# Normalised tiles transposed by DMA instead of by TensorE, and scaled in place by VectorE, in a two-layer hybrid backbone

### What is the reference?

```python
def rms_norm(x, g):
    xf = x.astype(jnp.float32)
    y = xf * lax.rsqrt(jnp.mean(xf * xf, axis=-1, keepdims=True) + EPS)
    return (y * g.astype(jnp.float32)).astype(x.dtype)
...
    for l in range(DEPTH):
        update_ctx = l < DEPTH - 1
        ...
        h = rms_norm(x, g_pre_mix[l]) * (1.0 + sc1) + sh1
        hc = rms_norm(ctx, g_pre_mix[l]) * (1.0 + sc1c) + sh1c
        y, yc = token_mixer(h, hc, w_in[l], sink[l], w_conf_dw[l], b_conf_dw[l], conf_ln_g[l],
                            conf_ln_b[l], w_sc_dw[l], g_group[l], w_out[l], cos, sin, update_ctx)
        x = x + gt1 * rms_norm(y, g_post_mix[l])
        h = rms_norm(x, g_pre_ffn[l]) * (1.0 + sc2) + sh2
        x = x + gt2 * rms_norm(conv_ffn(h, w_up[l], w_ffn_dw[l], w_down[l]), g_post_ffn[l])
        if update_ctx:
            ctx = ctx + gt1c * rms_norm(yc, g_post_mix[l])
            hc = rms_norm(ctx, g_pre_ffn[l]) * (1.0 + sc2c) + sh2c
            ctx = ctx + gt2c * rms_norm(conv_ffn(hc, w_up[l], w_ffn_dw[l], w_down[l]), g_post_ffn[l])
```

### What does the change do?

For every group but the first three of layer 0's "pre" stage (groups 4, 0 and 1), SyncE issues one transposing DMA for each normalised tile, from XN straight into the tile's 128 columns of all eight row blocks of HT. Before it, SyncE waits until the earlier readers of those columns are done. VectorE then applies scale and shift to HT in place, one instruction for each row block of a group. A buffer XN is free once its own DMA has landed, not once the whole group has been transposed.

```diff
--- before.py
+++ after.py
@@ -167,9 +167,15 @@
         "short": 0.186, "tail": -0.098, "late": -0.409, "next": 0.027, "up": 0.343, "gated": 0.639}
 
 
+def crossed(gid):
+
+
+    return gid[0:2] != (0, "pre") or gid[2] in (2, 3)
+
+
 def packed(gid):
 
-    return (2 if gid[2] < 4 else 4) if gid[0:2] == (0, "pre") else 1
+    return 2 if gid[2] < 4 else 4
 
 
 def bank_end(gid, k):
@@ -178,13 +184,13 @@
 
 def ht_name(gid, k):
 
-    if gid[1] == "tail":
-        return "hd" if k % 2 else "ht"
     return "hd" if packed(gid) > 1 and k // packed(gid) % 2 else "ht"
 
 
 def hts_of(gid):
 
+    if crossed(gid):
+        return [("ha", gid, 7)]
     ks = {}
     for k in range(8):
         ks[ht_name(gid, k)] = k
@@ -363,9 +369,9 @@
         for i in items:
             yield from load(i, x0, key + (i,))
 
-    def norm(u, t, src, gid):
+    def norm(u, t, src, gid, i):
         yield "ACT", [src, hold("xn", t)]
-        xn_free = take("xn", t, "tr", gid, 7)
+        xn_free = take("xn", t, *(("xt%d" % t, u) if crossed(gid) else ("tr", gid, 7)))
         step("sq", ("ACT", 1.14, ("sq", u)), u=u, t=t, src=src, xn_free=xn_free)
         yield "DVE", [("sq", u)]
         step("ms", ("DVE", 0.11, ("ms", u)), u=u, t=t)
@@ -373,8 +379,25 @@
         step("rstd", ("POOL", 0.53, ("rstd", u)), u=u, t=t)
         yield "DVE", [("rstd", u)]
         step("xn", ("DVE", 0.67, ("xn", u)), u=u, t=t)
+        if crossed(gid):
+            yield "SP", [("xn", u)] + clear_of(gid)
+            step("xt", ("SP", 0.1, ("xt%d" % t, u), 2.5), u=u, t=t, i=i, clear=clear_of(gid))
+
+    def clear_of(gid):
+        l, stage, g = gid
+        if stage == "tail":
+            return [ends["pj_done", l, len(PASSES) - 1]]
+        return [("up", l - 1, 0 if g in (0, 1) else 1, NFF - 1)] if l else []
+
+    def affine(gid, group, us, which):
+        for k in range(8):
+            yield "DVE", [("xt%d" % (i % 4), u) for u, i in zip(us, group)] + [("ab", gid[0], which)]
+            step("ha", ("DVE", 0.06 + len(group) * 128 / 3840, ("ha", gid, k)), gid=gid, k=k, tiles=group, us=us, which=which)
 
     def transposes(gid, group, us, which, banks, rank=0.0):
+        if crossed(gid):
+            yield from affine(gid, group, us, which)
+            return
         per = packed(gid)
         for k in range(8):
             f_free = None
@@ -403,7 +426,7 @@
                 u = tile_of[(l, "pre", i)]
                 us.append(u)
                 slots[u % 3] = [("xn", u)]
-                spawn(norm(u, t, ("x_ld%d" % (u % 3), u), gid))
+                spawn(norm(u, t, ("x_ld%d" % (u % 3), u), gid, i))
             spawn(transposes(gid, GROUPS[g], us, 0, (0, 1, 2, 3) if g == 0 else banks), -0.1)
 
     def win_loads(l):
@@ -727,7 +750,7 @@
 
     def finish(l, u, i, w, yb, final, y, t1, t, gid):
         if gid is not None:
-            spawn(norm(u, t, ("res", u, 1), gid), RANK["norm"])
+            spawn(norm(u, t, ("res", u, 1), gid, i), RANK["norm"])
         yield from post(l, u, i, w, yb, final, y, t1, gid is not None)
 
     def tail(l, nT):
@@ -848,7 +871,7 @@
                     yield from load(8, False, (l, "again", 8))
                     v = tile_of[(l, "again", 8)]
                     slots[v % 3] = [("xn", v)]
-                    spawn(norm(v, 0, ("x_ld%d" % (v % 3), v), gid))
+                    spawn(norm(v, 0, ("x_ld%d" % (v % 3), v), gid, 8))
                     us[g].append((8, v))
                 if len(us[g]) == len(GROUPS[g]):
                     spawn(transposes(gid, GROUPS[g], [v for _, v in sorted(us[g])], 0, (6, 7)))
@@ -924,7 +947,7 @@
         yield from gates(1, l, [])
 
     def gates_next(l):
-        yield "SP", [("ht", (l, "pre", g), 7) for g in (2, 3, 4)]
+        yield "SP", [e for g in (2, 3, 4) for e in hts_of((l, "pre", g))]
         yield from gates(0, l, [])
 
     spawn(program())
@@ -1541,6 +1564,17 @@
                 ts(HT[:, k, c0:c0 + n], psb[f][:, o:o + n], ab[:, 2 * which, r, k:k + 1], ALU.mult,
                    ab[:, 2 * which + 1, r, k:k + 1], ALU.add).then_inc(*mark("hd", gid, k))
 
+            def ha(gid, k, tiles, us, which):
+                n = len(tiles) * 128
+                c0 = tiles[0] * 128
+                r = 0 if tiles[0] < 16 else 1
+                ab = abv[gid[0] % 2]
+                for u, i in zip(us, tiles):
+                    w.wait_ge(*after("xt%d" % (i % 4), u))
+                w.wait_ge(*after("ab", gid[0], which))
+                h = HT[:, k, c0:c0 + n]
+                ts(h, h, ab[:, 2 * which, r, k:k + 1], ALU.mult, ab[:, 2 * which + 1, r, k:k + 1], ALU.add).then_inc(*mark("ha", gid, k))
+
             def gsq(l, T, ch, tb, tb_free):
                 N = tgeom(T)[1]
                 free(tb_free)
@@ -1661,7 +1695,7 @@
 
             w.wait_ge(*after("const"))
             through({"modc": modc, "ab": ab, "ms": ms, "xn": xn, "nln": nln, "cw": cw, "rotm0": rotm0, "rotm1": rotm1, "uc": uc, "pp": pp,
-                     "hb": hb_, "mu": mu, "cen": cen, "nrm": nrm, "aff": aff, "zc": zc, "hd": hd, "gsq": gsq, "gmul": gmul, "short3": short3, "shortz": shortz,
+                     "hb": hb_, "mu": mu, "cen": cen, "nrm": nrm, "aff": aff, "zc": zc, "hd": hd, "ha": ha, "gsq": gsq, "gmul": gmul, "short3": short3, "shortz": shortz,
                      "den": den, "rec": rec, "av": av, "zms": zms, "zsc": zsc, "zev": zev, "pss": pss, "pms": pms, "post": post, "tap1": tap1, "tap2": tap2})
 
         def pool_program(pool):
@@ -1781,6 +1815,12 @@
             def vec(l):
                 sp.dma_start(out=VECS[l % 2][:], in_=d_vec[l]).then_inc(*landed("vec", l))
 
+            def xt(u, t, i, clear):
+                w.wait_ge(*after("xn", u))
+                for e in clear:
+                    w.wait_ge(*after(*e))
+                sp.dma_start_transpose(out=HT[:, :, i * 128:(i + 1) * 128], in_=XN[:, t, :]).then_inc(*landed("xt%d" % t, u))
+
             def u_out(l, idx, g, N, us):
                 a, b = {0: (0, 527), 3: (15, 558), 4: (271, 543)}.get(g, (15, 527))
                 off = 1823 if g == 4 else 512 * g
@@ -1840,7 +1880,7 @@
                     outs.append(u)
 
             sp.dma_start(out=CCF[:], in_=d_cc).then_inc(*landed("cc"))
-            through({"vec": vec, "sink": sink, "gc_out": gc_out, "gates": gates, "x_in": x_in, "x_out": x_out, "u_in": u_in, "u_out": u_out, "gg_ld": gg_ld})
+            through({"vec": vec, "sink": sink, "gc_out": gc_out, "gates": gates, "x_in": x_in, "x_out": x_out, "xt": xt, "u_in": u_in, "u_out": u_out, "gg_ld": gg_ld})
             for u in outs[-3:]:
                 w.wait_ge(*after("x_st%d" % (u % 3), u))
 
```

### Where does the old version spend its time?

One profiled execution on the slowest core, in us unless ns is written; L12 is line 12 of the kernel. 1 busy time (PEld: TensorE's weight loads), 2 busy tenths in 40 slices (PEclk: granted clock), 3 DMA queues, 4 the chain that ended last, 5 costly groups with the idle time before them and its releaser, 6 DMA issues.

```text
span 1842.3 us, 35504 instructions; the slowest of 8 cores (1826.0 to 1842.3 us)
## 1 busy us (share of the span) xinstructions
PE 1657.0 (90%) x11696; PEld 890.5 (48%) x11696; DVE 1097.0 (60%) x2160; ACT 955.1 (52%) x1754; POOL 626.8 (34%) x633
## 2 busy tenths in 40 slices
PE   1796998877999999999999898988789999999997
PEld 1453544444555544555544444444345555445543
DVE  1342555587888832799812245557669885168941
ACT  2541667775765523555613426688756553135521
POOL 2130312444454333333333222123344343343423
PEclk9898998888999999999999899999979999999999
DMA  9638777877487532433232444722238663344512
GB/s 189 171 70 154 126 158 148 181 173 163 104 174 119 86 94 91 104 70 67 42 88 92 81 101 81 151 82 93 93 103 169 109 106 77 115 113 83 90 48 80
DMA packets 63922, 204.33 MB, mean 111 GB/s; under 512 B 7424, under 2 KB 19328, under 8 KB 62208
## 3 DMA queue, kind: packets, MB, share of 16 engines
q0 software_dynamic: 27072, 103.96, 34.5%
q1 hardware_dynamic: 36672, 98.11, 16.5%
HBM read 268.03 MB, written 37.97 MB: 166 GB/s over the span
## 4 chain that ended last, share of the span: by engine, by line
PE 76%; DMA 6%; DVE 6%; ACT 5%; issue 5%; POOL 2%; SPq 0%; DVEq 0%; POOLq 0%; ACTq 0%
PE psf L1095 74%; DVE BIG L1428 3%; DMA BIG<-wada 2%; DMA XT<-x 2%; ACT TMP L1271 2%; PE psf L1117 2%; DMA BIG<-u 1%; ACT BIG L1271 1%; ACT HT L1271 1%; POOL STAT L1675 1%; DVE TMP L1428 1%; DMA XT<-xs_scratch 1%; ACT XN L1271 1%; DVE BIG L1420 0%; POOL XT L1747 0%
## 5 line engine op out<-in xcount | busy, mean ns | idle before, releaser
L1095 PE MATMUL psf<-HT,BIG 128*128 128x386 bf16 (+5 forms) x4960 | 901.0, 341 | 11.0 <-DVE XN L1420 3.2
L1095 PE MATMUL psf<-BIG 128*128 128x512 bf16 (+7 forms) x4392 | 623.9, 326 | 57.4 <-ACT BIG L1271 26.7
L1095 PEld LDWEIGHTS psf<-HT,BIG 128*128 128x128 bf16 x4960 | 481.6, 98 | 397.9 <-issue 22.5
L1428 DVE SCALAR_TENSOR_TENSOR BIG<-psf,VEC,BIG 128x448 f32<-128x448 f32 (+4 forms) x968 | 583.3, 626 | 57.9 <-ACT BIG L1271 20.4
L1095 PEld LDWEIGHTS psf<-BIG 128*128 128x128 bf16 (+2 forms) x4392 | 291.3, 100 | 380.9 <-issue 140.2
L1271 ACT ACTIVATE BIG<-psf,VEC 128x384 f32<-128x384 f32 (+2 forms) x484 | 283.8, 588 | 271.4 <-PE psf L1095 269.1
L1271 ACT ACTIVATE TMP<-psf 128x512 f32<-128x512 f32 (+1 forms) x164 | 97.0, 592 | 359.6 <-PE psf L1095 355.4
L1675 POOL TENSOR_TENSOR STAT<-STAT,NHALF 128x1 f32<-128x1 f32 x138 | 86.5, 628 | 482.3 <-DVE STAT L1425 480.9
L1771 POOL TENSOR_TENSOR BIG<-BIG 128x1152 bf16<-128x1152 bf16 (+1 forms) x88 | 197.2, 2240 | 153.2 <-DVE BIG L1428 153.0
L1271 ACT ACTIVATE BIG<-psf 128x512 bf16<-128x512 f32 (+4 forms) x371 | 200.4, 592 | 68.9 <-PE psf L1095 54.1
L1747 POOL TENSOR_TENSOR XT<-XT,TMP 128x512 f32<-128x512 f32 x136 | 172.8, 1290 | 54.9 <-DVE TMP L1428 54.7
(11 more groups left out here) (82 smaller groups left out, 917.3 us busy)
## 6 DMA issues: line engine op xcount, KB each, us to landing
BIG<-wup POOLq DMA_DIRECT2D x88, 512.0 KB, 6.1
xs_scratch<-XT SPq DMA_DIRECT2D x52, 512.0 KB, 3.1
XT<-xs_scratch SPq DMA_DIRECT2D x51, 512.0 KB, 4.0
BIG<-wada POOLq DMA_DIRECT2D x40, 512.0 KB, 8.5
XT<-x SPq DMA_DIRECT2D x32, 512.0 KB, 6.6
BIG<-win POOLq DMA_DIRECT2D x28, 512.0 KB, 7.0
BIG<-wdn POOLq DMA_DIRECT2D x22, 512.0 KB, 6.4
BIG<-u SPq DMA_DIRECT2D x32, 270.0 KB, 6.2
```

The lines of the kernel that those rows point to most:

```text
L1095: return pe.matmul(out, lhsT, rhs, start=start, stop=stop, skip_group_check=True)
L1428: return dve.scalar_tensor_tensor(out=out, in0=in0, scalar=s, in1=in1, op0=op0, op1=op1)
```

### How fast was the old version?

| | |
|---|---|
| median of 3 runs | 1842.47 us (1841.58 to 1843.45) |
| the profiled execution | 1844.1 us, span of its slowest core 1842.3 us (cores 1826.0 to 1842.3) |
| TensorE busy | 1657.0 us, 90% of the span |
| VectorE busy | 1097.0 us, 60% |
| ScalarE busy | 955.1 us, 52% |
| GpSimd busy | 626.8 us, 34% |
| SyncE's DMA queue, share of 16 engines | 16.5% |
| GpSimd's DMA queue, share of 16 engines | 34.5% |

### What was expected?

TensorE was taken to bound the kernel in the down-projections and the start of layer 1, busy 345.45 of 360 us. The gains 14 + 7 + 6 + 2 - 7 = 22 us gave 1820 us, between 1786 and 1868.

### What happened to the run time?

The kernel now needs 1.2% more time.

With the change the kernel takes 1865.54 us (median of 9 runs, 1844.75 us for the kernel before beside them). The ratio is 1.012, with a 95% interval of 1.0088 to 1.0152: slower by 1.2%, where 1820 us was predicted. The ratio leaves out the executions in which a die ran at a lower clock, so it is not quite that of the two medians.

The account below looks back on a forecast made before the run.

Parts of the forecast that it names:

- DMA contention: Layer 0's tail: engines 70% busy; 18 transposes of perhaps 4 us on all engines would nearly fill them.
- 7 of 12.27 us gained in layer 0's tail: Layer 0's tail: with waits between TensorE, VectorE and ScalarE, only 7 of 12.27 us of transposes come off the path.
- 7 us given back there: Layer 0's tail: 7 us taken back for late weights and loads as transposing DMAs fill the DMA engines.
- Hidden latency: Groups done last aren't read first by the next projection or up-projection, so 3 to 6 us of latency should stay hidden.
- The 14 us where TensorE bounds the kernel: Between 700 and 1060 us TensorE is 96% busy, so about 14 of 14.91 us should come off.
- ScalarE's relief: ScalarE loses 84 of 96 evictions of 740 ns, about 62 us in all, mostly hidden.
- VectorE got 39 us more work: VectorE: 128 scalings instead of 44, about 0.4 us each, roughly 27 us more in all, mostly hidden.
- the 2 us of the start: Start of layer 0: its two groups add perhaps 2 us of gain.
- layer 1's tail: Stage of layer 1 like layer 0's tail: 6 of 11.69 us of transposes come off.
- The named rival: Transposing DMAs cost 10 us or more, hold up x loads and weights in both tails; near 1880 us; chance of slower 0.31.

### Why was the prediction wrong?

The prediction was 1820 us, as the sum of 14 us gained where TensorE bounds the kernel, 7 and 6 us in the tails of layers 0 and 1 (the stages before each FFN), 2 us at the start, less 7 us for DMA contention in layer 0's tail. Measured were 1865.54 us, slower by 1.2% (0.88% to 1.52%).

**The main cause.** The kernel is slower because one stage of layer 0, from the first attention score through the tail to the end of the first up-projection, grew from 486.4 to 524.0 us (median of the cores), which is more than all that the change gains elsewhere. With TensorE transposing in this stage alone, and the rest of the change kept, it took 487.0 us and the kernel 1831.89 us, ratio 0.9902 (0.9868 to 0.9936). Of the 37.6 us in the stage, 22.1 are there even when the transposing DMAs are replaced by copies of 8 columns and nearly all scalings are left out (508.5 us): they come with the order of the instructions, which is made anew when the transposes leave TensorE. In it TensorE waits more for the attention's and tail's chains of small steps: without transfers and scalings it waits 38.2 us of the stage for VectorE, where it had waited 21.8. Another 11.7 us come from the turning itself (524.0 against 512.3 us with plain copies of the same bytes), 2.0 from the copies' traffic (512.3 against 510.3) and 1.8 from VectorE's scalings (510.3 against 508.5; beside the turning, scalings of 8 instead of 512 columns gave back 6.7).

In the whole kernel turning weighs more than in this stage, since it also holds back single cores later on. With plain copies in place of all transposing DMAs the ratio was 0.9971 (0.9957 to 0.9986) instead of 1.012, a difference of 1.5%. So the loss needs both: with plain copies, or with TensorE transposing in this one stage, the kernel is a little faster than before the change.

**The failed step: 7 of 12.27 us gained in layer 0's tail, and 7 us given back there.** The prediction took TensorE's time for transposes off a stream that otherwise stayed as it was. Here the order of every engine is woven from the durations of the steps, so taking work away moved all the rest. TensorE's idle time in the stage rose from 60.6 to 94.0 us. With neither transfers nor scalings it is 79.2 us, and these 18.6 us more are already above the 12 us of transposes taken away. The net of the stage was forecast as 0 and came out as +37.6. The 7 us for contention were too few as well: turning and traffic took 13.7.

**The clock.** The prediction left it out. In the stage TensorE's clock was granted at half (1.2 instead of 2.4 GHz) for 57.6 us before and 110.1 us after (means of the cores), and for 96.0 us with neither transfers nor scalings; it was busy during 37.0, 66.6 and 64.4 us of these. By an estimate the 29.6 us more of work at half clock cost half their length, about 15 us, which eats up the 12 us of transposes: TensorE's busy time in the stage went from 425.6 to 429.6 us although it does less. The Trainium skill, in "TensorE: Matmul & The Clock Gate", Part 1, says that the default state is throttled and activity releases it; the traces agree in kind, since the stage in which TensorE idled 33 us more had 52 us more at half clock.

**DMA contention: right in kind, not in form.** 4 us of all DMA engines were guessed for each transpose, and a steady slowing. By its packets of 256 bytes on core 0 one transpose takes 1.8 us of all 16 engines on average, stalls included (108.1 us for 60), and it lands in 3.1 us alone. What costs time are single stalls: 31 of the 480 transposes of the 8 cores took over 12 us, up to 25.5, all of them beside a load that GpSimd had in flight, and GpSimd's loads of modulation weights issued between 300 and 345 us took up to 22.0 us, where none took over 11 before. Of 480 plain copies of the same bytes 9 took over 12 us, the longest 15.2. The Trainium skill, in "DMA: Bandwidth & Descriptors", section "Latency and other measured facts", gives an effective 261 GB/s for the transposing DMA with a non-contiguous middle dimension, measured on one kernel, an estimate of 1.0 us for 256 KB; the trace disagrees with that here, with 1.8 us on the engines. The same page, under "Rules for kernel authors", says that a transpose next to ordinary DMAs needs nothing, by which it means no waiting for the sake of right results; in time, the stalls above are what such neighbours cost here. With transposing DMAs put beside the old order the stage took only 6 us more (493.1 against 487.0), so the same stalls cost less in one order than in the other.

**Hidden latency: right for most cores only.** That the late groups' transposes stay hidden at the start of layer 1's projection held on four cores (76 to 77 us to the first score, against 84 to 87 before). On the other four it took 86 to 92 us; on two of these a stall held up the projection's weights and TensorE waited 13.8 and 13.4 us. The time is that of the slowest core, and the slowest core went from 7.3 us behind the mean to 15.2: some 8 of the 21 us. With plain copies all cores took 76 to 80 us.

**What was right.** The 14 us where TensorE bounds the kernel: from the end of layer 0's first up-projection to layer 1's projection it took 349.8 instead of 368.5 us, 18.7 us less. ScalarE's relief of 57 us (62 forecast) was mostly hidden, as forecast; VectorE got 39 us more work, where 27 were forecast. A scaling of 512 columns was put at 0.4 us and took 403 ns in the median, 493 on average; the scalings' share of the stage's loss is 1.8 to 6.7 us. Two small terms were off: the 2 us of the start did not come (161.6 us to the first score against 160.3), and for layer 1's tail 6 us were forecast and 2.9 came: attention and tail together got 6 to 7 us longer and the up-projection behind them 9 us shorter.

**The named rival,** transposing DMAs of 10 us or more that end near 1880 us, was right in direction and in that loads and weights are held up. It had the cost of each transfer wrong, as the median landing is 5.0 us on the slowest core, and it has nothing of the new order, the larger part of the stage's loss. Layer 1's tail, where it expected the same, took 2.9 us less than before.

**What stays open.** Which placement in the new order does the harm. Giving the new steps their measured durations left the kernel at 1869.17 us, ratio 1.0111 (1.0063 to 1.016). Moving layer 1's modulation matmuls forward shortened their chain from 149.8 to 124.4 us, but the up-projection started no sooner (481.3 against 477.1 us), and it took the wait of 8.1 us at the end of the attention away without making the kernel faster (1867.91 us). The numbers by which the order ranks its chains of work were carried over from the kernel before, and only that of the modulation matmuls was varied: whether other ranks would give an order without the loss was not tried, so the 22 us are the price of this new order, not of every one. The latency of the small copies that stood in for the transposes is not in it, as far as the trace shows: TensorE never waited for one in the stage, VectorE 0.3 us. Why a transposing DMA and GpSimd's loads stall each other was not tried.

### What carries over to other kernels?

Where the order of the instructions is generated, a change that takes work off the busiest engine is a new schedule, and its price has to be read stage by stage, not from the work removed. Take work off an engine first where it is 96% busy, since the same change gained 18.7 us there and lost 37 us where the engine waited on chains. Keep transposing DMAs away from stretches in which GpSimd streams weights, and look at all cores: stalls that hit single cores set the time of the slowest.

### What did the hardware show that was not expected?

- A transposing DMA of 256 KB and GpSimd's loads beside it stall one another at times. In 313 to 320 us of core 0 its packets of 256 bytes took 107 ns on average, against 21 ns between 350 and 360 us; the 4 KB packets of GpSimd's loads took 1262 against 323 ns.
- Plain copies of the same bytes in pieces of 256 bytes took 19.9 ns for a packet on core 0, transposes 28.2 ns, and none of the 54 weight loads issued between 300 and 345 us took over 12 us beside the copies, where 11 of 49 took over 15 beside the transposes.
- At the start of layer 1's projection the stalls hit odd cores alone. In the seven kernels that have transposing DMAs there, 45 of them took over 12 us to land, all on cores 1, 3, 5 and 7. Why is not shown.
- SyncE's issue of a transposing DMA takes 1.22 us when nothing stands in the way, twice the 0.61 us of the plain copy, and it took 13.15 us in a stall; all that SyncE has to issue behind it waits.
- In two runs the granted clock of two cores of one die stood at 0.81 for 153 us of the up-projection, neither half nor full, and this stretch took 233 us instead of 205 to 208.
- A tensor_scalar of VectorE over 8 columns in place in SBUF took 280 ns and over 512 columns 403 ns: most of it is fixed.
